# Modulation vectors formed by TensorE in four column groups from blocks of 256 rows by 1024 columns, in a two-layer trunk on one core

## The chip, the cores and the metric

One core of a Trainium2 chip runs the whole program. The metric is the device time of one execution in microseconds (us), lower is better. Engines are named as the profile names them: PE is TensorE's matmul, PEld its weight load, DVE is VectorE, ACT is ScalarE, POOL is GpSimd and SP the engine that issues most transfers.

## The reference, cut to what matters

One inference step of a backbone of two layers over 640 tokens (one context request of 128, one latent request of 512), all in float32. Each layer begins with a modulation by a conditioning vector:

```python
mod = (jax.nn.silu(cond) @ lp["ada_w"] + lp["ada_b"])[:, None, :]
sh_a, sc_a, gt_a, sh_m, sc_m, gt_m = jnp.split(mod, 6, axis=-1)
h = x * (1 + sc_a) + sh_a
```

`ada_w` is 1024 by 6144, so `mod` has six vectors of 1024 numbers, for each of two conditioning vectors (`c` for latent tokens, `c_ctx` for context tokens). Then follow one input projection, three token mixers (gated linear attention, chunked gMLP, windowed attention with 8 heads), their merge by sigmoid gates, an output projection, a LayerNorm, and a mixture of 16 experts of which each token takes two. Vectors 0 and 1 (shift and scale of `h`) are needed at a layer's start, vectors 2 to 5 after its merge.

## The kernel before, in words

The program is written out by hand for each engine. `build_tables` lists, for each layer, the PSUM jobs in the order in which PE fills them; they go round four slots of PSUM, and PE may fill job n only when job n-4 has been moved out by ACT or DVE (`wait_slot`). It lists the weight blocks too (at most 128 rows by 2048 numbers, 1 MB), which SP loads into a ring of six places; a place is loaded again when the job named beside the block is filled.

Stages of a layer, in time: the start or boundary (features are normalised and modulated), projections, linear attention (jobs `o`, moved by ACT), then the attention and merge stage, the output projection with LayerNorm and router (jobs `y`, `h2T`, `lg`), and the experts.

**The attention and merge stage.** A loop over 20 units `u` (one query tile and two heads each): PE computes scores (jobs `s`), DVE and ACT the softmax, PE transposes the weights (`pT`) and multiplies by the values (`pv`, moved by DVE at L1922). Beside it go 24 merge steps `m`, each a gate projection (job `gate`, 32 matmul records of 320 columns), a branch projection (job `proj`, 16 records) and a modulation block. Steps 0 to 15 lie in the loop over units, steps 16 to 23 behind it, alone. Layer 0 has a modulation block in all 24 steps (the last eight are for vectors 0 and 1 of layer 1), layer 1 in the first 16: 40 blocks in all. The first two vectors of layer 0 are made at the start of the program, by PE, in four column groups (L655): for each of the eight row tiles four matmuls, each with a weight of 32 columns (two conditioning columns and 30 zeros, `cond_pad`) over 512 columns of `ada_w`, into partitions 32j to 32j+31 of PSUM.

**A modulation block before** is 1024 rows by 256 columns of `ada_w`. DVE multiplies it row by row with the conditioning and adds over the eight row tiles (`row_sums`, L547 and L549, called from `conditioned`): 16 instructions for two sums of 128 by 256, in `acc`. PE then adds over the partitions: for vectors 2 to 5 by two matmuls with a weight of 32 ones (`modulation`), moved by DVE onto the bias that POOL has loaded (`staged`, 33 by 256) and stored by POOL to `mod_rows` in DRAM; for vectors 0 and 1 of the next layer by four matmuls of two columns (`column_sums`, L558), moved by DVE into `mod3` (`first_mod`, L564). PE waits at L1266 for DVE's sums. A float32 matmul stands in the trace as two records, and so does its weight load.

**Around it.** Behind step 23 DVE adapts `mod` (L1960 and the three lines behind it), then waits for `merged` and prepares the LayerNorm rows (some 13 us); POOL waits for `merged` and for the last modulation block and then loads `x3` back (L996), for which DVE waits before it moves the first `y` job.

Of the kernel before, what the change touches and what calls it, by code (L numbers as in the profile page):

```python
# [38 lines left out]
MOD_FIRST, MOD_ALL = 8, 24  # L39
# [49 lines left out]

def mod_beside(m):  # L90

    return (MOD_FIRST + m) % MOD_ALL

MERGE_STEPS = 24
GROUP = 32
STAGED = GROUP + 1
# [23 lines left out]
def build_tables(l):  # L120
# [56 lines left out]
    def gate(m):  # L177
        half, n, q = merge_step(m)
        if q % 2 == 0:
            block(("mg", half, n, q // 2), ("gate", half, n, q + 1))  # L180
            block(("wb", half, n, q // 2), ("proj", half, n, q + 1))
        b = mod_beside(m)
        if modulated(l, m):
            block(("ada", b), ("mod", b))
        job("A", "gate", half, n, q)

    def branch(m):
        job("D", "proj", *merge_step(m))
        if modulated(l, m):
            job("D", "mod", mod_beside(m))  # L190
# [122 lines left out]
def build_program(nc, A):  # L313

    with ExitStack() as ctx:
# [41 lines left out]
        staged = [ar[0:STAGED, 11264 + 256 * i:11520 + 256 * i] for i in range(2)]  # L357
# [24 lines left out]
        acc = [xr[:, 1280 + 512 * i:1792 + 512 * i] for i in range(2)]  # L382
# [46 lines left out]
        class Layer:  # L429

            def __init__(self, l):
# [18 lines left out]
                self.acc_ready = sem("acc_ready")  # L450
# [89 lines left out]
        def row_sums(step, block, sums):  # L540

            w = block.rearrange("p (k c) -> p k c", k=KD)
            for k in range(KD):
                for c in range(2):
                    out, scalar = sums[:, 256 * c:256 * (c + 1)], cs[:, KD * c + k:KD * c + k + 1]
                    if k == 0:
                        last = nc.vector.tensor_scalar(out, w[:, k, :], scalar, None, ALU.mult)  # L547
                    else:
                        last = nc.vector.scalar_tensor_tensor(out=out, in0=w[:, k, :], scalar=scalar, in1=out, op0=ALU.mult, op1=ALU.add)  # L549
                if k < KD - 1:  # L550
                    step(last)
            return last

        def column_sums(ps, sums):

            for ct in range(2):
# [3 lines left out]
            return last  # L560

        def first_mod(b, ps):

            return nc.vector.tensor_tensor(mod3[:, 2 * b:2 * b + 2, :], ps[:, 0:4].rearrange("p (f c) -> p f c", c=2),  # L564
                                           vec[:, V_NEXT + 2 * b:V_NEXT + 2 * b + 2].unsqueeze(2).to_broadcast([P, 2, 2]), ALU.add)

# [21 lines left out]
        def vector_loads(l):  # L588
# [3 lines left out]
            if l < DEPTH - 1:  # L592
                yield vst[V_NEXT:V_ADA, :], A["ada_b"][l + 1, 0:2 * D].rearrange("(r c) -> r c", c=P)
# [213 lines left out]
        def layer(block, l, was, on):  # L807
# [4 lines left out]
            def block_source(l, name):  # L812
                kind = name[0]
                if kind == "ada":
                    return A["ada_w"][next_layer if name[1] < MOD_FIRST else l, :, 256 * name[1]:256 * (name[1] + 1)].rearrange("(k p) c -> p k c", p=P)
# [117 lines left out]
            def _(pool):  # L933
# [35 lines left out]
                def bias_load(b):  # L969

                    pool.dma_start(staged[b % 2], A["ada_b"][l, 256 * b:256 * (b + 1)].partition_broadcast(STAGED)).then_inc(on.mod_staged[b % 2], 16)

                pool.wait_ge(on.states_in, 4)
                for b in range(MOD_FIRST, MOD_FIRST + 2):
                    bias_load(b)
                for b in range(MOD_FIRST, MOD_ALL):
                    on.wait_moved(pool, ("mod", b))
                    pool.dma_start(mod_rows[b // 4 - 2, :, 256 * (b % 4):256 * (b % 4 + 1)], staged[b % 2][0:STAGED:GROUP, :]).then_inc(on.mod_staged[b % 2], 16)  # L978
                    if b + 2 < MOD_ALL:
                        pool.wait_ge(on.mod_staged[b % 2], 16 * (2 * ((b - MOD_FIRST) // 2) + 2))  # L980
                        bias_load(b + 2)
                for staged_rows in on.mod_staged:
                    pool.wait_ge(staged_rows, 16 * (MOD_ALL - MOD_FIRST))
# [11 lines left out]
                on.wait_moved(pool, ("mod", MOD_FIRST - 1 if l < DEPTH - 1 else MOD_ALL - 1))  # L995
# [46 lines left out]
            def _(pe):  # L1042
# [44 lines left out]
                pe.wait_ge(on.vectors_in, 16 * (6 if l < DEPTH - 1 else 5))  # L1087
# [175 lines left out]
                def modulation(m, b):  # L1263

                    ps = on.wait_slot(pe, ("mod", b))
# [14 lines left out]
                def branch(m):  # L1280
# [10 lines left out]
                    if modulated(l, m):  # L1291
                        modulation(m, mod_beside(m))

                for u in range(UNITS // 2):
# [47 lines left out]
                for t in range(T + 1):  # L1342
                    for cb in range(4 if t < T else 0):
# [5 lines left out]
                        last.then_inc(on.filled, 1)  # L1349
                    for key in router_order(t):  # L1350
# [363 lines left out]
            def _(dve):  # L1714
# [36 lines left out]
                def modulation(b):  # L1751
                    ps = on.wait_filled(dve, ("mod", b))
                    if b < MOD_FIRST:
                        moved(first_mod(b, ps))
                        return
                    dve.wait_ge(on.mod_staged[b % 2], 16 * (2 * ((b - MOD_FIRST) // 2) + 1))
                    if b // 4 - 2 == 2:
                        moved(V.scalar_tensor_tensor(out=staged[b % 2], in0=ps[0:STAGED, 0:256], scalar=1.0, in1=staged[b % 2], op0=ALU.add, op1=ALU.add))
                    else:
                        moved(tt(staged[b % 2], ps[0:STAGED, 0:256], staged[b % 2], ALU.add))  # L1760
# [131 lines left out]
                def conditioned(m):  # L1892

                    b = mod_beside(m)
                    row_sums(step, on.wait_block(dve, ("ada", b)), acc[b % 2]).then_inc(on.acc_ready, 1)

                def gated(m):
# [17 lines left out]
                    if modulated(l, m):  # L1915
                        modulation(mod_beside(m))
# [6 lines left out]

                for u in range(UNITS // 2):
# [17 lines left out]
                    if gate_beside(u) is not None:  # L1942
                        conditioned(gate_beside(u))
# [8 lines left out]
                for m in range(MERGE_LATE, MERGE_STEPS):  # L1952
                    if modulated(l, m):
                        conditioned(m)
# [3 lines left out]
                if l < DEPTH - 1:  # L1958
                    on.wait_moved(dve, ("mod", MOD_FIRST - 1))
# [263 lines left out]
```

## Time and profile before

| | |
|---|---|
| time, median of 3 runs | 2102.02 us (2101.32 to 2102.88) |
| span of the profiled execution | 2100.0 us |
| PE busy | 2010.4 us, 96% |
| PEld busy | 1348.4 us, 64% |
| DVE busy | 964.4 us, 46% |
| ACT busy | 486.3 us, 23% |
| chain that ended last | PE 83%, DMA 8%, DVE 6% |
| granted TensorE clock, mean | 0.982 |

Busy time is the union of an engine's instructions; PE's ends are modelled, so pitches are read from starts. In a row of a timeline the columns are start in us, length in us, engine, line and operation, what is written from what, the shape and the number of records, and in brackets the engine's idle time before it with what ended it.

### The profile page before, as it was taken

The numbers are of one execution on the slowest core, as the hardware profiler recorded it, in microseconds if no ns is written. First come the engines' busy times: TensorE is split into PE (matmuls) and PEld (weight loads), VectorE is DVE, ScalarE is ACT, GpSimd is POOL, SyncE is SP. The second block draws the span as 40 slices with busy tenths as digits, with TensorE's granted clock in tenths as the row PEclk, the third lists the DMA queues.
The fourth block names the chain that finished last, engine by engine and source line by source line (L and its number), as shares of the span: only waits on it lengthen the run. The fifth ranks groups of instructions, "written<-read, shape, count | busy, mean of one in ns | idle before, by whom it ended". The sixth has DMA issues, their size and how long they took to land.

```text
span 2100.0 us, 25029 instructions
## 1 busy us (share of the span) xinstructions
PE 2010.4 (96%) x9957; PEld 1348.4 (64%) x9957; DVE 964.4 (46%) x2068; ACT 486.3 (23%) x778; POOL 140.3 (7%) x198
## 2 busy tenths in 40 slices
PE   6999999999999998999889999999999999999995
PEld 3787776677767786333457877766677677853333
DVE  1136118667766776111172350286677316651116
ACT  1241103433420001111143411134334200101112
POOL 2000000000010003000030000000000000020001
PEclk8999999999999999999999999999999999989998
DMA  9691112324243515998671111124232422369994
GB/s 371 217 333 48 33 51 72 126 90 141 74 163 128 211 54 206 357 365 331 250 267 60 61 50 32 50 73 143 82 133 72 170 81 100 119 229 355 368 341 171
DMA packets 169509, 345.31 MB, mean 164 GB/s; under 512 B 10865, under 2 KB 124081, under 8 KB 159729
## 3 DMA queue, kind: packets, MB, share of 16 engines
q1 hardware_dynamic: 141712, 248.97, 33.5%
q0 software_dynamic: 21024, 72.00, 9.3%
q10 hardware_dynamic: 6656, 22.71, 2.7%
q8 instruction: 83, 1.36, 0.3%
q14 instruction: 34, 0.27, 0.0%
HBM read 286.17 MB, written 60.10 MB: 165 GB/s over the span
## 4 chain that ended last, share of the span: by engine, by line
PE 83%; DMA 8%; DVE 6%; ACT 1%; issue 1%; POOL 1%; SPq 0%; POOLq 0%; DVEq 0%; ACTq 0%
PE PS L1044 78%; DMA store<-in_expert_w_up_dram 4%; PE PS L1048 4%; DMA ar<-in_ada_w_dram 1%; DVE ar L1725 1%; DMA mg<-rows_h,idxi 1%; DMA xr<-out_y_dram 1%; DVE xr L549 1%; ACT store L1514 0%; POOL rows L1016 0%; DMA mg<-rows,posi 0%; DVE store L1725 0%; ACT ar L1514 0%; DMA store<-rows,posi 0%; PE PS L558 0%
## 5 line engine op out<-in xcount | busy, mean ns | idle before, releaser
L1044 PE MATMUL PS<-store 128*128 128x320 f32 (+2 forms) x4192 | 1102.0, 424 | 2.6 <-DVE ar L1725 1.7
L1044 PEld LDWEIGHTS PS<-store 128*128 128x128 f32 (+1 forms) x4192 | 780.7, 189 | 297.1 <-issue 19.1
L1044 PE MATMUL PS<-store,mg 128*64 (+2 forms) x2152 | 499.1, 536 | 22.1 <-DMA store<-in_expert_w_up_dram 12.3
L1044 PEld LDWEIGHTS PS<-store,mg 128*64 128x64 f32 (+1 forms) x2152 | 233.6, 155 | 236.7 <-issue 211.9
L549 DVE SCALAR_TENSOR_TENSOR xr<-store,cs,xr 128x256 f32<-128x256 f32 x560 | 246.7, 482 | 10.0
L1514 ACT ACTIVATE xr<-PS 128x256 f32<-128x256 f32 (+1 forms) x108 | 56.1, 525 | 554.8 <-PE PS L1044 554.8
L1514 ACT ACTIVATE ar<-PS 128x640 f32<-128x640 f32 (+4 forms) x131 | 86.8, 694 | 373.1 <-PE PS L1048 188.9
L1725 DVE TENSOR_TENSOR mg<-PS,mg 128x256 f32<-128x256 f32 x33 | 14.0, 425 | 317.4 <-ACT mg L1514 317.4
L1514 ACT ACT_TABLE_LOAD x112 | 143.7, 1283 | 2.0
L1725 DVE TENSOR_TENSOR ar<-PS,xr 128x640 f32<-128x640 f32 x32 | 26.4, 825 | 153.2 <-PE PS L1044 153.2
L1514 ACT ACTIVATE mg<-PS 128x256 f32<-128x256 f32 x66 | 25.4, 384 | 241.6 <-PE PS L1044 223.3
L1048 PEld LDWEIGHTS PS<-const,mg 128*128 128x128 f32 x386 | 41.5, 140 | 55.0 <-issue 50.3
L1725 DVE TENSOR_TENSOR ar<-PS,const 128x512 f32<-128x512 f32 x32 | 22.1, 690 | 94.2 <-PE PS L1044 93.9
L602 PE MATMUL PS<-const 128*128 128x128 f32 x346 | 51.4, 318 | 10.9 <-ACTq L1711 8.1
L1048 PE MATMUL PS<-const,mg 128*128 128x128 f32 x386 | 57.8, 282 | 4.1 <-DMA mg<-rows_h,idxi 3.8
L978 POOL DMA_DIRECT2D mod_rows<-ar x32 | 17.8, 555 | 651.6 <-DVE store L1922 337.9
L1514 ACT ACTIVATE ar<-ar,sm 128x513 f32<-128x513 f32 (+2 forms) x80 | 55.9, 699 | 12.6 <-DVE sm L1934 12.2
L602 PEld LDWEIGHTS PS<-const 128*128 128x128 f32 x346 | 48.9, 169 | 13.5 <-issue 9.8
L1934 DVE CUSTOM_DVE_ANT_0 ar<-PS,const,sink 128x512 f32<-128x512 f32 (+2 forms) x80 | 56.9, 716 | 0.0
L1514 ACT ACTIVATE store<-PS 128x512 f32<-128x512 f32 (+1 forms) x36 | 22.2, 639 | 125.7 <-PE PS L1044 117.4
L1725 DVE TENSOR_TENSOR mg<-ar 128x640 f32<-128x640 f32 x16 | 12.5, 822 | 76.9 <-ACT er L1514 76.9
L1044 PE MATMUL PS<-ar,store 64*128 64x256 f32 (+1 forms) x352 | 43.6, 369 | 2.9 <-DVE ar L1725 1.6
(249 smaller groups left out, 1408.1 us busy)
## 6 DMA issues: line engine op xcount, KB each, us to landing
store<-in_w_in_dram SPq DMA_DIRECT2D x50, 1024.0 KB, 7.3
store<-in_ada_w_dram SPq DMA_DIRECT2D x43, 1024.0 KB, 5.0
store<-in_expert_w_gate_dram SPq DMA_DIRECT2D x33, 1024.0 KB, 8.5
store<-in_expert_w_up_dram SPq DMA_DIRECT2D x33, 1024.0 KB, 10.8
store<-in_expert_w_down_dram SPq DMA_DIRECT2D x33, 1024.0 KB, 5.6
rows<-const POOLq DMA_DIRECT2D x2, 8960.0 KB, 36.4
rows<-ar ACTq DMA_DIRECT2D x33, 512.0 KB, 8.9
mg<-rows SPq DMA_DIRECT2D x27, 512.0 KB, 11.9
```

What stands on the lines that cost most here:

```text
L549: last = nc.vector.scalar_tensor_tensor(out=out, in0=w[:, k, :], scalar=scalar, in1=out, op0=ALU.mult, op1=ALU.add)
L602: nc.tensor.transpose(ps[:, 0:P], ident, ident)
L978: pool.dma_start(mod_rows[b // 4 - 2, :, 256 * (b % 4):256 * (b % 4 + 1)], staged[b % 2][0:STAGED:GROUP, :]).then_inc(on.mod_staged[b % 2] ...
L1044: return nc.tensor.matmul(out, lhsT, rhs, start=start, stop=stop, skip_group_check=True)
L1048: return nc.tensor.transpose(out, in_, ident[0:n, 0:n])
L1514: return nc.scalar.activation(out, in_, func, **kw)
L1725: return V.tensor_tensor(out, a, b, op)
L1934: moved(V.tensor_tensor_reduce(out=pbuf[i % 4][:, 0:keys], in0=ps[:, 0:keys], in1=mask_of(n), scale=-(HD ** -0.5), scalar=own, op0=ALU.add ...
```

## The change

A modulation block becomes 256 rows by all 1024 columns of one vector; a vector is four such blocks (`part` 0 to 3), still one block per merge step. `row_sums`, `column_sums`, `first_mod` and DVE's `conditioned` go. PE multiplies the block itself: two row tiles times four column groups, eight matmuls with a weight of 32 columns from `cond_wide` over 256 columns, into one PSUM job. DVE adds each job to `mod_acc` (128 by 256; two copies), which POOL has filled with the bias by four loads a vector. POOL stores a finished vector by two transfers. Vectors 0 and 1 of the next layer are turned by two PE transposes each (jobs `turn`) and copied to `mod3`: vector 0 at step 21, vector 1 behind the four `y` jobs of tile 0. The adaptation of `mod` moves from the end of the merge behind `residual(0)` in that stage. New at the head of the attention stage: DVE waits for the last `o` job, fills `cond_wide` by two copies, and PE waits for them (`cond_ready`) ahead of its first scores.

```diff
 def mod_beside(m):
 
-    return (MOD_FIRST + m) % MOD_ALL
+    return (2 + m // MOD_PARTS) % VECTORS, m % MOD_PARTS
...
+TURNED_BESIDE = 21
...
     for t in range(T + 1):
         for cb in range(4 if t < T else 0):
             job("D", "y", t, cb)
+        if t == 0 and l < DEPTH - 1:
+            job("D", "turn", 1)
...
-        acc = [xr[:, 1280 + 512 * i:1792 + 512 * i] for i in range(2)]
+        cond_wide = xr[:, 1280:1280 + 32 * KD]
...
-            for k in range(KD):
-                for c in range(2):
-                    out, scalar = sums[:, 256 * c:256 * (c + 1)], cs[:, KD * c + k:KD * c + k + 1]
-                    if k == 0:
-                        last = nc.vector.tensor_scalar(out, w[:, k, :], scalar, None, ALU.mult)
-                    else:
-                        last = nc.vector.scalar_tensor_tensor(out=out, in0=w[:, k, :], scalar=scalar, in1=out, op0=ALU.mult, op1=ALU.add)
...
-                for c in range(2):
-                    last = nc.tensor.matmul(ps[:, 2 * ct:2 * ct + 2], sums[:, 256 * c + P * ct:256 * c + P * (ct + 1)],
-                                            cst("pick")[:, c:c + 2], start=c == 0, stop=c == 1, skip_group_check=True)
...
+                def bias_load(v):
+
+                    for j in range(4):
+                        bias = A["ada_b"][l + 1 if v < 2 else l, D * v + 256 * j:D * v + 256 * (j + 1)]
+                        pool.dma_start(mod_acc[v % 2][32 * j:32 * (j + 1), :], bias.partition_broadcast(32)).then_inc(on.mod_staged[v % 2], 16)
...
-                on.wait_moved(pool, ("mod", MOD_FIRST - 1 if l < DEPTH - 1 else MOD_ALL - 1))
+                on.wait_moved(pool, ("mod",) + LAST_MOD[l])
                 pool.dma_start(x3, y_out.rearrange("(t p) d -> p t d", p=P)).then_inc(on.x_back, 16)
...
-                    pe.wait_ge(on.acc_ready, m + 1)
-                    if b < MOD_FIRST:
-                        last = column_sums(ps, acc[b % 2])
-                    else:
-                        for c in range(2):
-                            last = mm(ps[GROUP * c:GROUP * (c + 1), 0:256], cst("ones")[:, 0:GROUP], acc[b % 2][:, 256 * c:256 * (c + 1)], True, True)
+                def modulation(v, part):
+
+                    ps = on.wait_slot(pe, ("mod", v, part))
+                    w = view(on.wait_block(pe, ("ada", v, part)), 2)
+                    for k in range(2):
+                        for j in range(4):
+                            last = mm(ps[32 * j:32 * (j + 1), 0:256], cond_wide[:, 32 * (2 * part + k):32 * (2 * part + k + 1)],
+                                      w[:, k, 256 * j:256 * (j + 1)], k == 0, k == 1)
+                    last.then_inc(on.filled, 1)
+
+                def vector_turned(v):
+
+                    on.wait_moved(pe, ("mod", v, MOD_PARTS - 1))
+                    ps = on.wait_slot(pe, ("turn", v))
+                    for h in range(2):
+                        last = turn(ps[:, P * h:P * (h + 1)], mod_acc[v % 2][:, P * h:P * (h + 1)])
                     last.then_inc(on.filled, 1)
...
+                pe.wait_ge(on.cond_ready, 1)
                 for u in range(UNITS // 2):
...
+                on.wait_moved(dve, ("o", PAIRS - 1, T - 1))
+                step(V.tensor_copy(cond_wide, cst("att_mask")[:, 0:2 * P]))
+                V.tensor_copy(cond_wide.rearrange("p (k m) -> p m k", k=KD)[:, 0:2, :], cs[:, :].rearrange("p (c k) -> p c k", c=2))\
+                    .then_inc(on.cond_ready, 1)
...
-                    if gate_beside(u) is not None:
-                        conditioned(gate_beside(u))
...
-                if l < DEPTH - 1:
-                    on.wait_moved(dve, ("mod", MOD_FIRST - 1))
+                def next_modulation():
+
+                    vector_turned(1)
+                    on.wait_moved(dve, ("turn", 1))
...
                     if t < T - 1:
                         residual(t)
+                    if t == 0 and l < DEPTH - 1:
+                        next_modulation()
```

## Rows read from the trace of the kernel before

**Rows 1.** The page: busy time by engine, the chain by engine.

```profile
PE 2010.4 (96%) x9957; PEld 1348.4 (64%) x9957; DVE 964.4 (46%) x2068; ACT 486.3 (23%) x778; POOL 140.3 (7%) x198
...
PE 83%; DMA 8%; DVE 6%; ACT 1%; issue 1%; POOL 1%; SPq 0%; POOLq 0%; DVEq 0%; ACTq 0%
```

**Rows 2.** Busy time by stretch: stretch, length, PE, PEld, DVE, ACT, POOL, granted clock.

```profile
313.00:612.00 299.00, 297.53 (x1528) 205.93 (x1526) 216.98 (x557) 120.60 (x188) 16.59 (x30) 1.00 0.31 102
...
1655.00:1750.00 95.00, 94.90 (x352) 66.80 (x352) 11.60 (x15) 6.21 (x8) 4.21 (x8) 1.00 0.34 117
```

**Rows 3.** PE's waits, 313 to 716 us: in total, times, longest.

```profile
PE PS L1044 <- DVE mg L1725: 1.0, 1, 1.0
PE PS L1044 <- DVE store L1922: 0.8, 3, 0.4
PE PS L1044 <- DVE ar L1725: 0.8, 1, 0.8
```

**Rows 4.** Groups on DVE: count, busy us, mean ns, idle before.

```profile
L549 DVE SCALAR_TENSOR_TENSOR xr<-store,cs,xr 128x256 f32<-128x256 f32 x560 | 246.7, 482 | 10.0
...
L547 DVE TENSOR_SCALAR xr<-store,cs 128x256 f32<-128x256 f32 x80 | 24.4, 347 | 0.0
...
L1725 DVE TENSOR_TENSOR ar<-PS,ar 128x256 f32<-128x256 f32 x40 | 16.8, 420 | 23.7 <-PE PS L1044 22.6 <-DMA xr<-out_y_dram 0.4
```

**Rows 5.** Timeline at the start: four column groups, PE and its weight loads.

```profile
17.32 1.92 PE L655 MATMUL PS<-mg,ar 128*32 128x512 f32 x16
...
17.77 0.13 PEld L655 LDWEIGHTS PS<-mg,ar 128*32 128x32 f32 x4 [0.30 <-issue]
18.20 0.13 PEld L655 LDWEIGHTS PS<-mg,ar 128*32 128x32 f32 x4 [0.30 <-issue]
```

**Rows 6.** Timeline of step 0 in layer 0, and the wait after step 1.

```profile
323.81 4.47 PE L1044 MATMUL PS<-store 128*128 128x320 f32 x16
...
328.21 0.63 PE L1044 MATMUL PS<-xr,const 128*32 128x256 f32 x4
...
328.76 0.44 PE L1048 MATMUL PS<-const,ar 128*128 128x128 f32 x2
...
329.46 0.41 DVE L1725 TENSOR_TENSOR ar<-PS,ar 33x256 f32<-33x256 f32 x1
...
330.01 0.49 PE L1044 MATMUL PS<-ar,store 64*128 64x128 f32 x4 [0.81 <-DVE ar L1725]
...
346.93 0.49 PE L1044 MATMUL PS<-ar,store 64*128 64x128 f32 x4 [0.22 <-DVE store L1922]
```

**Rows 7.** Timeline near the end of layer 0's merge: column sums between projections.

```profile
689.71 10.39 PE L1044 MATMUL PS<-store 128*128 128x320 f32 x38
...
699.94 0.95 PE L558 MATMUL PS<-const,xr 128*128 128x2 f32 x8
...
700.75 13.17 PE L1044 MATMUL PS<-store 128*128 128x320 f32 x48
```

**Rows 8.** Timeline at layer 0's first scores, and a small copy at the start.

```profile
313.05 0.39 PE L1044 MATMUL PS<-ar,store 64*128 64x128 f32 x4
313.27 0.38 ACT L1514 ACTIVATE xr<-PS 128x256 f32<-128x256 f32 x1 [18.57 <-PE PS L1044]
...
8.42 0.18 DVE L671 COPY ar<-cs 128x16 f32<-128x16 f32 x1 [0.36 <-ACT cs L614]
```

**Rows 9.** Timeline of the output projection's first two tiles in layer 0.

```profile
716.43 0.87 POOL L996 DMA_DIRECT2D xr<-out_y_dram  x1 [99.37 <-DVE mod L564]
...
730.12 0.42 DVE L1725 TENSOR_TENSOR ar<-PS,ar 128x256 f32<-128x256 f32 x1 [0.38 <-DMA xr<-out_y_dram]
...
730.60 14.08 PE L1044 MATMUL PS<-store,mg 128*128 128x256 f32 x64 [0.83 <-DVE ar L1725]
731.04 0.42 DVE L1725 TENSOR_TENSOR ar<-PS,ar 128x256 f32<-128x256 f32 x1
...
740.77 1.28 DVE L1984 SCALAR_TENSOR_TENSOR xr<-xr,st,ar 128x1024 f32<-128x1024 f32 x1
```

More of the change, by code:

```diff
@@ L38 @@
 UNITS = T * HEADS
-MOD_FIRST, MOD_ALL = 8, 24
+VECTORS, MOD_PARTS = 6, 4
 RING = 6
@@ L88, in key_tiles, with mod_order @@
     return local + cached if n == 1 else cached + local
+def mod_order(l):
+    return [(2 + n) % VECTORS for n in range(VECTORS if l < DEPTH - 1 else VECTORS - 2)]
 def mod_beside(m):
-    return (MOD_FIRST + m) % MOD_ALL
+    return (2 + m // MOD_PARTS) % VECTORS, m % MOD_PARTS
 MERGE_STEPS = 24
-GROUP = 32
-STAGED = GROUP + 1
+LAST_MOD = {0: (1, MOD_PARTS - 1), 1: (VECTORS - 1, MOD_PARTS - 1)}
+TURNED_BESIDE = 21
 def modulated(l, m):
@@ L183, in gate @@
         if modulated(l, m):
-            block(("ada", b), ("mod", b))
+            block(("ada",) + b, ("mod",) + b)
         job("A", "gate", half, n, q)
@@ L189, in branch @@
         if modulated(l, m):
-            job("D", "mod", mod_beside(m))
+            job("D", "mod", *mod_beside(m))
+        if m == TURNED_BESIDE and l < DEPTH - 1:
+            job("D", "turn", 0)
     for u in range(UNITS // 2):
@@ L355, in build_program @@
         mod3 = mod[:, :].rearrange("p (f c) -> p f c", c=2)
-        staged = [ar[0:STAGED, 11264 + 256 * i:11520 + 256 * i] for i in range(2)]
+        mod_acc = [ar[:, 11264 + 256 * i:11520 + 256 * i] for i in range(2)]
         lng = br[:, 5120:5632]
@@ L449, in __init__ @@
                 self.vectors_in, self.gates_in, self.mixer_in, self.router_in = (sem(n) for n in ("vectors_in", "gates_in", "mixer_in", "router_in"))
-                self.acc_ready = sem("acc_ready")
+                self.cond_ready = sem("cond_ready")
                 self.softplus, self.decay_ready, self.exp_ready, self.qk_ready = (
@@ L814, in block_source @@
                 if kind == "ada":
-                    return A["ada_w"][next_layer if name[1] < MOD_FIRST else l, :, 256 * name[1]:256 * (name[1] + 1)].rearrange("(k p) c -> p k c", p=P)
+                    rows = slice(256 * name[2], 256 * (name[2] + 1))
+                    return A["ada_w"][next_layer if name[1] < 2 else l, rows, D * name[1]:D * (name[1] + 1)].rearrange("(k p) c -> p k c", p=P)
                 if kind == "win":
@@ L1291, in branch @@
                     if modulated(l, m):
-                        modulation(m, mod_beside(m))
+                        modulation(*mod_beside(m))
+                    if m == TURNED_BESIDE and l < DEPTH - 1:
+                        vector_turned(0)
+                pe.wait_ge(on.cond_ready, 1)
                 for u in range(UNITS // 2):
@@ L1749, in first_equal, with modulation, vector_turned @@
                     return V.scalar_tensor_tensor(out=out, in0=run, scalar=1.0, in1=eq, op0=ALU.is_equal, op1=ALU.mult)
[L1751 to L1758, printed above, removed]
-                    else:
-                        moved(tt(staged[b % 2], ps[0:STAGED, 0:256], staged[b % 2], ALU.add))
+                def modulation(v, part):
+                    ps = on.wait_filled(dve, ("mod", v, part))
+                    sums = mod_acc[v % 2]
+                    if part == 0:
+                        dve.wait_ge(on.mod_staged[v % 2], 96 * (mod_order(l).index(v) // 2) + 64)
+                    else:
+                        on.wait_moved(dve, ("mod", v, part - 1))
+                    if part == 0 and v == 4:
+                        moved(V.scalar_tensor_tensor(out=sums, in0=ps[:, 0:256], scalar=1.0, in1=sums, op0=ALU.add, op1=ALU.add))
+                    else:
+                        moved(tt(sums, ps[:, 0:256], sums, ALU.add))
+                def vector_turned(v):
+                    ps = on.wait_filled(dve, ("turn", v))
+                    moved(V.tensor_copy(mod3[:, 8 * v:8 * v + 8, :].rearrange("p (j h) c -> p h j c", h=2),
+                                        ps[:, 0:256].rearrange("p (h j m) -> p h j m", h=2, j=4)[:, :, :, 0:2]))
                 if l:
@@ L1915, in gated @@
                     if modulated(l, m):
-                        modulation(mod_beside(m))
+                        modulation(*mod_beside(m))
+                    if m == TURNED_BESIDE and l < DEPTH - 1:
+                        vector_turned(0)
                 def values_moved(m):
@@ L2017, in _ @@
                         residual(t)
+                    if t == 0 and l < DEPTH - 1:
+                        next_modulation()
                     for key in router_order(t):
```

46 lines of the change are left out of this document (13 added, 33 removed).

## The prediction

> **What bounds the kernel now.** The page first: TensorE is busy 96% of the span, VectorE 46%, and the chain that ended last is 83% TensorE and 6% VectorE [rows 1]. So VectorE's busy time is not a price; the question is where VectorE holds TensorE up. The change lies in the attention and merge stages, so the stretches come next: in the 299 us of steps 0 to 15 of layer 0 TensorE is busy 297.53 and VectorE 216.98 [rows 2]. VectorE has 82 us to spare there, with the row sums in. Then TensorE's waits from 313 to 716 us: those for VectorE sum to 2.6 us, of which 1.0 is the wait for the last merged row at the stage's end [rows 3]. Layer 1 has the same pattern of waits in its steps 0 to 15. The row sums, 246.7 + 24.4 = 271 us of VectorE [rows 4], therefore hide almost wholly behind TensorE, and taking them away can return at most these waits. All that TensorE gets to do in addition is paid in full.
>
> **What TensorE does for a block now.** A full-width float32 record of 320 columns has a pitch of (699.94 - 689.71)/38 = 0.269 us [rows 7], or 0.84 ns a column; 256 columns give 0.215. In step 0 the projection's 16 records should end at 323.81 + 16 x 0.269 = 328.11; the block of ones starts at 328.21 and the next work at 328.76 [rows 6]. It costs 0.65 us: 0.10 to enter, 0.55 for four records in two waves (two groups at once), leaving included. The column sums cost 700.75 - 699.94 = 0.81 us [rows 7].
>
> **What it will do.** The new block is 16 records of 256 columns with weights of 32 columns, two row tiles and four groups. The nearest rows are those of the program's start, where the same loop (row tiles outside, four groups inside) runs over 512 columns: 16 records in 1.92 us, with weight loads in fours at 17.77 and 18.20 [rows 5]. A wave of four records thus takes 0.43 us, what one record of 512 columns takes alone (512 x 0.84 ns): the four groups run at once, and the weights for a later wave load (0.13 us) while one streams. With 256 columns a wave is 0.215 us, still more than the 0.13 of its loads. So the new block has four waves where the ones have two: 0.65 + 2 x 0.215 = 1.08 us.
>
> The Trainium skill speaks against this: "TensorE: Matmul & The Clock Gate", Part 3, says that weight loads overlap with running matmuls only when the row groups differ, and here all four groups share all rows. By it the loads of a block's last three waves would stand open. The trace disagrees: at the start loads with all rows in use begin every 0.43 us, the time of the streaming alone [rows 5].
>
> Term by term, TensorE's path:
> - Steps 0 to 15 of both layers: 32 blocks x 0.43 = +13.8 us.
> - Part of it falls into waits. In step 0 the scores wait for the modulation to be moved: VectorE gets to it at 329.46, late from row sums and rotation, and TensorE goes on at 330.01 [rows 6]. Without row sums VectorE is free, so the end of the new block decides: its last wave starts near 328.21 + 3 x 0.215 = 328.86 and ends 0.63 - 0.215 = 0.42 later [rows 6], the addition takes 0.42 [rows 4] and the hand-over 0.14 (329.87 to 330.01 now): 329.84. That is 0.17 earlier rather than 0.43 later, a relief of 0.6. The three waits for a values copy (L1922, 0.8 together [rows 3], one of them in [rows 6]) lie behind the modulation's addition too: filled 0.43 later, but no more queued behind a late one, they shrink by some 0.24 each. Per layer 1.3, in both 2.6 us: -2.6.
> - Steps 16 to 22 of layer 0: entering and leaving narrow mode, which the column sums didn't need, is in the 1.08; against 0.81 that is +0.27 x 7 = +1.9. Step 23 costs nothing: TensorE waits 1.0 us there for VectorE's merge [rows 3], which covers 0.27; without this cover, 0.3.
> - Turning vector 0 at step 21: two transposes, four records of 0.11 (the rate of 128 columns) = +0.4.
> - The wait for `cond_ready`, twice. TensorE has its first scores start at 313.05, before ACT has moved the last `o` job (313.27 to 313.65) [rows 8]. Now VectorE waits for that, copies 256 columns (not in the trace; between 0.18, the copy of 16 columns [rows 8], and 0.42, an addition of 256 columns from PSUM [rows 4]; I take 0.35, that of the scalar product on the same 256 columns from SBUF [rows 4]), then 16 columns (0.18), with hand-overs of 0.05, 0.05 and 0.14: TensorE starts near 314.4. +1.35 each, +2.7; between 1.0 and 1.6 each by the copy and the hand-overs. Nothing covers it: behind the waiting TensorE are the scores and the gate projection, and the gates need no wait; behind the waiting VectorE are only the scores.
> - Output projection of layer 0. POOL's load of `x3` waits for the last modulation job, now an addition of 0.42 instead of 0.16: 0.25 later. VectorE waited 0.38 for it already [rows 9], and the adaptation of `mod` that leaves VectorE (about 1 us) brings nothing, since this load ends last. Then the new job `turn` stands in the round of four: TensorE's second tile, which could start at 730.60 when the first `y` job was moved [rows 9], first turns and must now have the second moved (731.04 + 0.42 + 0.25), so it starts at 731.8. Its three first jobs of 3.44 last to 742.1. The fourth needs `turn` moved, and VectorE does this only behind `residual(0)`, which ends at 742.05 [rows 9] + 0.25; with the copy (0.25) TensorE goes on at 742.65. Before, the four ended at 730.60 + 13.75 = 744.35, now at 742.65 + 3.44 = 746.1: +1.8. From here TensorE is the slower engine in this stage, so it is not returned.
> - At nothing: VectorE's additions (40 x 0.42 = 17 us against 271 removed), POOL's bias loads (hidden by two or more steps of 17 us), the blocks' transfers (as many, as large, as early).
>
> Sum: 13.8 - 2.6 + 1.9 + 0.4 + 2.7 + 1.8 = +18.0 us on the profiled span of 2100.0. The median is 2.0 above this span and I keep that: 2102.0 + 18.0 = 2120.0 us, 0.86% more.
>
> **Rivals.**
> 1. Weight loads stand open. Of four waves three pay 0.13 us [rows 5]: 40 x 3 x 0.13 = +15.6, so 2135.5 us. Against it: the pitch of 0.43 at the start. For it: the shorter wave leaves only 0.08 of slack. The skill's rule on row groups, above, would give this.
> 2. The groups don't run at once. 16 records in a row x 0.215 = 3.44 instead of 0.88 us, + 40 x 2.56: 2222 us. Against it: both the start and the ones [rows 5, 6].
> 3. Faster: VectorE's row sums slow TensorE in SBUF itself, unseen as waits. They cover 271 us; from a slowing of 6.6% (18.0 us) there the change breaks even, and at 10% it gives 2120.0 - 27 = 2093 us. Against it: records of 320 columns have a pitch of 0.269 with row sums beside them [rows 7] and (94.90 - 0.16)/352 = 0.269 in layer 1's last steps without any [rows 2].
> 4. No change: the longer blocks fall into slack that the busy times don't show (ends of matmuls are modelled). This needs 14 of the 18 us; the next starts follow directly on the block [rows 6], so I see room for the counted waits alone. Some 2104 us.
> 5. Waits grow beyond the sum: `turn` and `cond_ready` cost twice what I give them: +4.5, so 2124.5, inside the range.
>
> **How the numbers follow.** Forecast with rival 5: 0.87; rival 1: 0.06; rival 2: 0.02; rival 3: 0.02; rival 4: 0.03. The range goes by the terms' bounds. Low: the two waits of 0.8 vanish in both layers (-3.2), steps 16 to 22 at 0.1 each (all of entering and leaving hidden), the waits for `cond_ready` at 0.5 each (the copies overlap each other and ACT's end), the output projection at 0.5 (transposes alone): 13.8 - 3.2 + 0.7 + 0.4 + 1.0 + 0.5 = +13.2: 2115; with the spread of the runs (2.0 us wide) some 2114. High: no relief, 0.43 for each of steps 16 to 22, twice the waits' 1.1 for `cond_ready`, 3.5 for the output projection: 13.8 + 3.0 + 0.4 + 4.4 + 3.5 = +25.1: 2127. I give 2114 to 2127. A measurement tells about 0.2% (4.2 us) from no change: slower 0.95, same 0.03, faster 0.02.
>
> **What would show it.** In the trace after: block records that start in fours, waves 0.215 us apart, 1.08 us from projection to next work; VectorE's busy time near 964 - 271 + 17 = 710 us; TensorE idle 1.35 us ahead of each layer's first scores, for VectorE; the second tile's fourth `y` job waiting for the turned vector. Wrong would be: waves of 0.34 (rival 1), one record at a time (rival 2), projections with a pitch under 0.269 (rival 3), or any new wait in the merge steps.

## The result and the profile after

The changed kernel takes 2121.59 us (median of 4 runs, 2118.82 to 2124.84), the kernel before 2102.45 beside it. The ratio on record is 1.0084 with a 95% interval of 1.0070 to 1.0098: slower, by 0.84%. The two medians alone differ by 19.1 us (0.91%), which lies inside this interval; below, differences in us are always between medians. The forecast was 2120.0 in a range of 2114 to 2127. The profiled execution has a span of 2122.3 us.

The page of the changed kernel, the lines that answer to [rows 1]; then its busy time by stretch (stretch, length, PE, PEld, DVE, ACT, POOL, granted clock), which answers to [rows 2]:

```profile
PE 2026.4 (95%) x10409; PEld 1352.3 (64%) x10409; DVE 703.8 (33%) x1434; ACT 486.2 (23%) x778; POOL 134.2 (6%) x190
...
PE 85%; DMA 8%; DVE 4%; issue 1%; ACT 1%; POOL 1%; SPq 0%; DVEq 0%; ACTq 0%; POOLq 0%
```

```profile
314.00:621.00 307.00, 305.28 (x1725) 210.64 (x1724) 105.77 (x288) 120.57 (x188) 12.61 (x24) 1.00 0.30 100
```

VectorE lost 261 us of work, TensorE gained 16, and the span grew by 22. In steps 0 to 15 of layer 0 VectorE is now busy a third of the time, and the stretch is longer all the same.

PE's timeline of the changed kernel at layer 0's first scores, then a modulation block (step 0) with the scores behind it, the values and first record of step 16, and the first two tiles of the output projection. Starts are what is read; a row's length and count end where the window that was asked for ends.

```profile
313.99 0.71 PE L1027 MATMUL PS<-mg,ar 64*128 64x128 f32 x8
315.81 0.49 PE L1027 MATMUL PS<-ar,store 64*128 64x128 f32 x4 [1.10 <-DVE xr L1926]
...
331.06 1.07 PE L1027 MATMUL PS<-store,xr 128*32 128x256 f32 x16
332.06 0.44 PE L1031 MATMUL PS<-const,ar 128*128 128x128 f32 x2
332.77 0.49 PE L1027 MATMUL PS<-ar,store 64*128 64x128 f32 x4 [0.27 <-DVE ar L1720]
...
621.61 0.81 PE L1027 MATMUL PS<-store 128*128 128x320 f32 x2 [0.39 <-DVE store L1922]
...
726.96 14.08 PE L1027 MATMUL PS<-store,mg 128*128 128x256 f32 x64 [0.77 <-DVE mg L1720]
741.83 0.41 PE L1031 MATMUL PS<-const,ar 128*128 128x128 f32 x2 [0.79 <-DVE ar L1720]
742.65 14.39 PE L1027 MATMUL PS<-store,mg 128*128 128x256 f32 x64 [0.41 <-DVE ar L1720]
```

The kernel before at the last linear attention job, at the same mark of step 16 and at the first output job:

```profile
312.50 0.71 PE L1044 MATMUL PS<-mg,ar 64*128 64x128 f32 x8
...
612.65 4.58 PE L1044 MATMUL PS<-store 128*128 128x320 f32 x16 [0.39 <-DVE store L1922]
...
715.69 14.08 PE L1044 MATMUL PS<-store,mg 128*128 128x256 f32 x64 [0.99 <-DVE mg L1725]
```

Read the marks as distances. The scores start 1.82 us after the last linear attention job begins, where it was 313.05 - 312.50 = 0.55: +1.27. The block takes 332.06 - 331.06 = 1.00 us to the next work, where the ones took 0.55 [rows 6]. From the first scores to step 16's first projection record behind the values: 621.61 - 315.81 = 305.80 now, 612.65 - 313.05 = 299.60 before, +6.20; the same +6.20 in layer 1. From there to the first output job: 726.96 - 621.61 = 105.35, before 715.69 - 612.65 = 103.04, +2.31. The output projection of tile 0 starts its second tile 15.69 us behind its first instead of 14.91 [rows 9] and this tile is 14.39 instead of 14.08 long: +1.1. The whole output projection, from its first to its last record's start, takes 77.34 us instead of 76.25 (77.39 and 76.33 in r2_changed_again and r1_before_again).

### The profile page after: what moved, and what is told of

It reads as the page before. It is cut to its first block, busy times and chain, and to the rows that moved or that the text cites. A ratio compares the mean times of both kernels' runs of the same rounds, so it can differ in the third digit from the quotient of the medians.

```text
span 2122.3 us, 25292 instructions
## 1 busy us (share of the span) xinstructions
PE 2026.4 (95%) x10409; PEld 1352.3 (64%) x10409; DVE 703.8 (33%) x1434; ACT 486.2 (23%) x778; POOL 134.2 (6%) x190
## 4 chain that ended last, share of the span: by engine, by line
PE 85%; DMA 8%; DVE 4%; issue 1%; ACT 1%; POOL 1%; SPq 0%; DVEq 0%; ACTq 0%; POOLq 0%
PE PS L1027 80%; PE PS L1031 4%; DMA store<-in_expert_w_up_dram 4%; DMA ar<-in_ada_w_dram 1%; DMA mg<-rows_h,idxi 1%; DVE ar L1720 1%; DMA store<-rows,posi 1%; DMA xr<-out_y_dram 1%; PE PS L581 1%; POOL rows L999 0%; ACT store L1509 0%; DVE xr L782 0%; DVE xr L783 0%; DMA rows<-ar 0%; ACT xr L700 0%
## 5 line engine op out<-in xcount | busy, mean ns | idle before, releaser
L962 POOL DMA_DIRECT2D mod_rows<-ar x16 | 9.1, 571 | 744.9 <-DVE store L1922 497.0
L1720 DVE TENSOR_TENSOR mg<-PS,xr 128x640 f32<-128x640 f32 x16 | 13.2, 825 | 97.1 <-PE PS L1027 97.1
L2145 DVE COPY mg<-PS 128x1024 f32<-128x1024 f32 x35 | 42.9, 1225 | 7.3 <-PE PS L1031 4.4
## 6 DMA issues: line engine op xcount, KB each, us to landing
mg<-rows SPq DMA_DIRECT2D x27, 512.0 KB, 12.6
```

Source lines behind the costliest of these rows:

```text
L962: pool.dma_start(mod_rows[v - 2, cond, :].rearrange("(j c) -> j c", j=4), mod_acc[v % 2][cond:P:32, :])\
L1720: return V.tensor_tensor(out, a, b, op)
L2145: moved(V.tensor_copy(xgT[s % 2], ps.rearrange("p (k s) -> p k s", k=KD)))
```

## The experiments

Kernels that leave part of the modulation out (e3, e4 and e6) send tokens to other experts: their profiles load 40, 37 and 38 blocks of each kind of expert weights where both whole kernels load 33. Their total times, 2204.4, 2158.0 and 2182.7 us, lie outside everything that their expectations name, and cannot answer the question; I read the stages of layer 0 ahead of the experts instead. e1, e2, e5, e6 and r1 are single executions. One number carries most of it, the length of steps 0 to 15 of layer 0, from the first scores to step 16's record as above. It came out the same to 0.01 us in two profiles of the kernel before and in two of the changed one. The expectations give this length as 298.9 and 305.1 us, 0.7 less than my marks do (299.60 and 305.80); their difference is the same.

**e1_cond_early.** The conditioning columns in a free place, filled early:

```diff
-        cond_wide = xr[:, 1280:1280 + 32 * KD]
+        cond_wide = ar[:, 8832:8832 + 32 * KD]
...
-                on.wait_moved(dve, ("o", PAIRS - 1, T - 1))
+                on.wait_filled(dve, ("kcT",))
```

(the two copies stand ahead of the linear attention now)

> The changed kernel with the conditioning columns (cond_wide) in a place that is free since the keys of the cache were turned, and filled behind the mixers' gating, long before the attention stage. Theory (each added wait and wave is paid on TensorE's path): the first scores follow the last linear attention job by 0.1 us instead of 1.37 us in both layers, all later stages shift by as much, about 2.5 us less in all than the changed kernel (2119 us). Rival (the wait is absorbed by slack later in the stage): the gap closes, but the last step of the stage ends where it did, time as the changed kernel, 2121.6 us.

PE's timeline:

```profile
312.93 0.71 PE L1027 MATMUL PS<-mg,ar 64*128 64x128 f32 x8
313.48 0.39 PE L1027 MATMUL PS<-ar,store 64*128 64x128 f32 x4
...
619.18 4.04 PE L1027 MATMUL PS<-store 128*128 128x320 f32 x14 [0.40 <-DVE store L1927]
```

The distance is 0.55 again, so the wait cost 1.27 us in each layer. The steps behind it take 305.70, 0.10 less than in the changed kernel: nothing was absorbed there. In layer 0 the output projection then took 77.61 us instead of 77.34, since the return of `x3` landed 0.26 later behind its first record, so a part came back in this profile. One run took 2120.63 us beside 2104.02 before, 16.6 more, where the changed kernel was 19.1 more. That fits the 2.5 us expected, but a single run is too coarse for them; the stages tell.

**e2_turn_early.** Vector 1 is copied behind the four jobs of tile 0:

```diff
                     step(last)
+                    if t == 0 and l < DEPTH - 1:
+                        vector_turned(1)
...
                 def next_modulation():
-                    vector_turned(1)
                     on.wait_moved(dve, ("turn", 1))
```

> The changed kernel with VectorE copying the turned vector 1 directly behind the four output jobs of tile 0 instead of behind the residual. Theory (the fourth job of tile 1 waits for this copy by the round of four slots): the 0.3 us by which tile 1's jobs are longer goes, tile 1 still starts 0.8 us late since it needs the second job moved; 0.3 us less by the stage's end, which the total time can't tell. Rival (the whole 1.1 us of this stage is VectorE's later copy and adaptation): tile 1 starts at its old distance too, 1.1 us less.

PE's timeline:

```profile
726.91 14.08 PE L1027 MATMUL PS<-store,mg 128*128 128x256 f32 x64 [0.78 <-DVE mg L1720]
...
742.75 14.08 PE L1027 MATMUL PS<-store,mg 128*128 128x256 f32 x64 [0.42 <-DVE ar L1720]
```

The second tile is 14.08 us long again instead of 14.39, so its fourth job did wait for this copy. It started 15.84 us behind the first, no earlier than without this edit (15.69), and the whole stage to its last output record shrank from 77.34 to 77.18 us: 0.16, of the 0.3 expected. The transfer of `x3` that the first job waits for landed 0.14 later than in the profile of the changed kernel and took the rest. The rival (1.1 us) is out.

**e3_one_row_tile.** Two waves a block instead of four, all else as it was:

```diff
-                    for k in range(2):
+                    for k in range(1):
...
-                                      w[:, k, 256 * j:256 * (j + 1)], k == 0, k == 1)
+                                      w[:, k, 256 * j:256 * (j + 1)], True, True)
```

> The changed kernel with only the first of the two row tiles of each modulation block multiplied (the second half of each block's product is left out): two waves a block instead of four, everything else (transfers, bias loads, additions, waits) unchanged. Theory (TensorE's waves are the cost): 0.43 us less in each of 40 blocks, -17.2 us, of which up to 2 come back as waits in steps 0 to 3: 2104 to 2107 us. Rival (the cost lies in the additions, the bias loads or the shape of the transfers): within 3 us of the changed kernel, 2119 to 2124 us.

```profile
313.86 0.49 PE L1027 MATMUL PS<-ar,store 64*128 64x128 f32 x4 [1.10 <-DVE xr L1926]
...
613.47 4.57 PE L1027 MATMUL PS<-store 128*128 128x320 f32 x16 [0.39 <-DVE store L1922]
```

PE's timeline: steps 0 to 15 take 299.61 us, 6.19 less than with four waves and the same as the kernel before (299.60). The transfers, the bias loads, the additions over 128 rows and the waits are all still there; only the waves went. So the 6.2 us per layer are TensorE's two added waves. It is 6.2 and not 16 x 0.43 = 6.9, since a part falls into waits: TensorE's four waits in steps 0 to 3 sum to 1.22 us here and to 0.62 with four waves.

**e4_no_row_sums.** The kernel before, seven eighths of the row sums left out:

```diff
-            for k in range(KD):
+            for k in range(1):
```

> The kernel before with seven of the eight row tiles of each block's sums left out on VectorE (a part of the modulation is missing): some 240 us of VectorE's work gone, TensorE's work unchanged. Theory (the sums were hidden but for waits of 1 to 1.5 us a layer): -1 to -3 us, 2099.5 to 2101.5 us. Rival (VectorE's sums slow TensorE in SBUF without a wait): -16 us at the 6.6% of the break-even, -24 us at 10%: 2078 to 2087 us.

```profile
312.53 0.39 PE L1039 MATMUL PS<-ar,store 64*128 64x128 f32 x4
...
611.78 4.57 PE L1039 MATMUL PS<-store 128*128 128x320 f32 x16 [0.39 <-DVE store L1917]
```

PE's timeline: 299.25 us instead of 299.60. From 313 to 612 us VectorE is busy 113.07 us instead of 216.98 [rows 2]; taking these 104 us away bought 0.35 us. The rival that VectorE slows TensorE in SBUF would have shortened it by 6 us or more; it is refuted. Even the 1 to 1.5 us a layer that the theory gave was too much for this kernel. Only the wait in step 0 shrank, from 0.81 us to 0.46: the modulation's addition now stands right behind VectorE's 0.82 us addition of the projection. The other waits stayed at 0.22, 0.22, 0.22 and 0.39.

**e5_groups_outside.** The same 16 records in another order:

```diff
-                    for k in range(2):
-                        for j in range(4):
+                    for j in range(4):
+                        for k in range(2):
```

> The changed kernel with the two loops of a block swapped: the four column groups outside, the two row tiles inside, the same 16 records in another order. Theory A (matmuls start in program order, and a group's second row tile waits for its first): of the eight matmuls only neighbours of different groups overlap, five steps of 0.43 us instead of two, +1.3 us a block, steps 0 to 15 of layer 0 some 20 us longer than the changed kernel's 305.1 us. Theory B (each group has its own order): waves as before, 305.1 us.

```profile
329.17 1.09 PE L1027 MATMUL PS<-store,xr 128*32 128x256 f32 x16
330.19 0.44 PE L1031 MATMUL PS<-const,ar 128*128 128x128 f32 x2
```

PE's timeline: the block takes 1.02 us against 1.00. The records still start in fours, 0.216 us apart, spread over 40 ns instead of 20. Steps 0 to 15 take 306.19, 0.39 more, where 16 x 0.02 makes 0.32. Theory A gave 20 us more and is refuted; four groups run at once in either order.

**e6_narrow_waves.** Half the columns to a wave:

```diff
-                            last = mm(ps[32 * j:32 * (j + 1), 0:256], cond_wide[:, 32 * (2 * part + k):32 * (2 * part + k + 1)],
-                                      w[:, k, 256 * j:256 * (j + 1)], k == 0, k == 1)
+                            last = mm(ps[32 * j:32 * (j + 1), 128 * k:128 * (k + 1)], cond_wide[:, 32 * (2 * part + k):32 * (2 * part + k + 1)],
+                                      w[:, k, 256 * j:256 * j + 128], True, True)
```

> The changed kernel with 128 columns per matmul instead of 256 (each row tile multiplies one half of the block's columns; the sum over row tiles is left out, so the modulation is not the reference's): the same 16 records and weight loads a block, half the streaming. It asks how near the loads are to deciding. If a load of 0.11 to 0.13 us must be over before its wave starts and only one is loaded ahead: waves 0.13 us apart. If loads never decide: 0.107 us apart, and a block is 0.43 us shorter than the changed kernel's 1.09, steps 0 to 15 of layer 0 at 298.9 us. If loads stand open behind each wave: 0.107 + 0.13 = 0.24 us apart, no shorter than now.

```profile
328.21 0.65 PE L1027 MATMUL PS<-store,xr 128*32 128x128 f32 x16
328.78 0.44 PE L1031 MATMUL PS<-const,ar 128*128 128x128 f32 x2
```

Its weight loads:

```profile
328.21 0.38 PEld L1027 LDWEIGHTS PS<-store,xr 128*32 128x32 f32 x16 [0.44 <-issue]
```

PE's timeline: the block takes 0.57 us, 0.43 less than with 256 columns, so a wave is 0.107 us shorter, as the streaming of 128 columns less at 0.84 ns a column makes it. The pitch of the later waves is 0.109 us, though a load of 32 columns still takes 0.11 from its start to its end, and all 16 loads are over after 0.38 us. Loads didn't decide even at half the width of the change. That settles rival 1 with a margin.

**h1_sums_per_vector.** If TensorE's waves are what costs and VectorE's sums are hidden, the blocks of 256 rows have another use: VectorE adds the four blocks of a vector into two sums of 128 by 1024, and TensorE adds over the partitions once a vector.

```diff
+                    for k in range(2):
+                        for c in range(2):
+                            out, at = vector_sums[c], KD * c + 2 * part + k
...
+                                last = V.scalar_tensor_tensor(out=out, in0=w[:, k, :], scalar=cs[:, at:at + 1], in1=out, op0=ALU.mult, op1=ALU.add)
...
-                    for k in range(2):
+                    for c in range(2):
                         for j in range(4):
-                            last = mm(ps[32 * j:32 * (j + 1), 0:256], cond_wide[:, 32 * (2 * part + k):32 * (2 * part + k + 1)],
-                                      w[:, k, 256 * j:256 * (j + 1)], k == 0, k == 1)
+                            last = mm(ps[32 * j:32 * (j + 1), 0:256], place[:, 1 - c:33 - c], vector_sums[c][:, 256 * j:256 * (j + 1)], c == 0, c == 1)
```

`place` is a column of ones between zeros, so that each conditioning lands in its own row; a block's place in the ring is free when VectorE has added it.

> The changed kernel with the row sums back on VectorE, but over a whole vector: each block of 256 rows by 1024 columns is added on VectorE (four instructions of 1024 columns) into two sums of 128 by 1024, and TensorE adds these over the partitions once a vector, in four column groups and four waves, 10 times in all instead of 40 blocks of either kernel. No wait for conditioning columns; vector 1 copied early behind tile 0. Theory (only TensorE's waves and waits are paid, VectorE's sums are hidden): the 32 blocks of ones at 0.65 us and 7 column sums at 0.81 go (-26.5 us), 9 vectors at 1.08 come (+9.7), two turns and the later second tile (+0.4 and +0.9): about -15.5 us against the kernel before, 14 to 17 us. Rival (VectorE's sums, longer per instruction, come late for TensorE or slow it): less than 8 us gained, with waits of TensorE for the sums in the trace.

2093.02 us (2090.22 to 2095.38) beside 2103.07: 0.9946, interval 0.9934 to 0.9959. It beats both kernels, by 10 us instead of the 14 to 17 expected. PE's timeline of its marks and of the second tile, and PE's waits from 312 to 720 us (total, times, longest):

```profile
313.75 0.39 PE L1036 MATMUL PS<-ar,store 64*128 64x128 f32 x4
...
608.90 14.26 PE L1036 MATMUL PS<-store 128*128 128x320 f32 x52 [0.39 <-DVE store L1946]
...
707.11 14.08 PE L1036 MATMUL PS<-store,mg 128*128 128x256 f32 x64 [0.78 <-DVE mg L1727]
723.02 0.41 PE L1040 MATMUL PS<-const,ar 128*128 128x128 f32 x2 [1.83 <-DVE ar L1727]
723.84 1.35 PE L1036 MATMUL PS<-store,mg 128*128 128x256 f32 x5 [0.42 <-DVE ar L1727]
```

```profile
PE PS L1036 <- DVE mg L1727: 1.6, 2, 0.8
PE PS L1036 <- DVE store L1946: 1.4, 3, 0.5
```

Steps 0 to 15 take 295.15, 4.45 less than before in each layer, where -16 x 0.65 + 4 x 1.08 = -6.1 was expected. Two reasons show. The waits for the values copy grew from 0.8 [rows 3] to 1.4: with a job less in a step the scores come nearer to the copies in the round of four slots. (The first of the two waits of 0.8 for `mg` is not new: at 330.04 us it takes the place of the 0.81 for the modulation [rows 6]; the second is the one at the stage's end.) And a block of ones shared its entry into narrow mode with the values behind it: where no block stands between, the change of mode costs 0.10 all the same. In the kernel before, at step 16:

```profile
602.45 8.78 PE L1044 MATMUL PS<-store 128*128 128x320 f32 x32
611.16 1.09 PE L1044 MATMUL PS<-ar 128*64 128x128 f32 x16
```

602.45 + 32 x 0.269 = 611.06, and the narrow records start at 611.16. So a block away with values behind it is worth 0.55 and not 0.65. That is so in 11 of the 12 steps that lost theirs, which makes the other 1.1 us. Steps 16 to 23 gave 4.8 us (98.21 from mark to mark against 103.04), where seven column sums less a vector and a turn make 4.2. The output projection gave 1.8 back, since the first job waits for the return of `x3`, 2.0 us here instead of 0.38 [rows 9]: the second tile starts 723.84 - 707.11 = 16.73 us behind the first, before 14.91.

**h2_split_return.** The same with the return of `x3` in two parts:

```diff
+                pool.wait_ge(on.bra_ready, GLA_H)
+                pool.dma_start(x3[:, 3:T, :], y_out[3 * P:TOK, :].rearrange("(t p) d -> p t d", p=P)).then_inc(on.x_back, 16)
                 pool.wait_ge(on.merged, KD)
                 on.wait_moved(pool, ("mod",) + LAST_MOD[l])
-                pool.dma_start(x3, y_out.rearrange("(t p) d -> p t d", p=P)).then_inc(on.x_back, 16)
+                pool.dma_start(x3[:, 0:3, :], y_out[0:3 * P, :].rearrange("(t p) d -> p t d", p=P)).then_inc(on.x_back, 16)
...
-                dve.wait_ge(on.x_back, 16)
+                dve.wait_ge(on.x_back, 32)
```

> The kernel with sums per vector (label h1_sums_per_vector), with the return of x3 split: tiles 3 and 4, whose place is free since the heads were gated, are loaded during the merge, and only tiles 0 to 2 (1.5 MB instead of 2.5) behind it. Theory (the second tile of layer 0's output projection waits for this transfer, 2.0 us in the profile of that kernel): the first job is moved when VectorE's preparation ends, some 13.0 us behind the first output job's start instead of 15.3; the second tile starts 1.5 to 2 us earlier, the total is 1.5 to 2.5 us less, 11.5 to 14 us less than the kernel before. Rival (the transfer is bound by its start and the expert loads beside it, not by its size): no change.

DVE's timeline, its last preparation and first moved job; then PE's second tile:

```profile
719.12 0.69 DVE L2006 TENSOR_SCALAR ar<-ar 128x1024 f32<-128x1024 f32 x1
719.85 0.42 DVE L1729 TENSOR_TENSOR ar<-PS,ar 128x256 f32<-128x256 f32 x1
```

```profile
706.47 14.08 PE L1038 MATMUL PS<-store,mg 128*128 128x256 f32 x64 [0.77 <-DVE mg L1729]
721.25 14.08 PE L1038 MATMUL PS<-store,mg 128*128 128x256 f32 x64 [0.42 <-DVE ar L1729]
```

No wait for the transfer is left: the first job is moved 13.4 us behind the first output record (15.3 in h1_sums_per_vector, 14.4 before [rows 9]), the second tile starts 14.78 behind instead of 16.7, and the stage is 1.95 us shorter, inside the 1.5 to 2 expected. In the total, 2090.88 (2089.72 to 2093.99) beside 2103.44 is 0.9938 (0.9924 to 0.9952): 12.6 us faster than the kernel before. It isn't told from h1_sums_per_vector by its time, whose interval it overlaps.

**e7_changed_mended.** The changed kernel with e1's, e2's and h2's edits together.

> The changed kernel with its added waits taken away: conditioning columns filled early, vector 1 copied early, return of x3 split as in h2_split_return. Theory (of the 18 us the two waits at the first scores are 2.5 and the output projection's part 1.1, the rest is TensorE's waves): 3.5 to 5 us less than the changed kernel, still 13 to 15 us slower than the kernel before. Rival (the waits were the larger part): within 8 us of the kernel before.

2118.33 us beside 2103.44: 1.0067 (1.0051 to 1.0083), so 14.9 us slower than the kernel before, where the changed kernel was 19.1 slower. The two intervals overlap, so the totals alone don't separate the two kernels; the stages do. The scores start 0.55 us behind the last linear attention job, steps 0 to 15 take 305.70 us, steps 16 to 23 take 105.35 and the output projection 76.12: 2 x 1.27 + 2 x 0.10 + 1.22 = 4.0 us less than the changed kernel, of the 3.5 to 5 expected. Against the kernel before, 2 x 6.10 + 2.31 - 0.13 = 14.4 us are left. With the waits at the scores and in the output projection gone, most of the loss stays. That is the share of the waves, with the changes of mode and the turn.

**r1_before_again and r2_changed_again.** Both kernels once more.

> The kernel before once more, for its stages. Theory (the experts' stage of layer 1, 189.8 us from its first to its last narrow matmul in the first profile of this kernel and 191 to 195.5 in all the others, varies with its transfers and not with the change): 190 to 195 us here, steps 0 to 15 again 298.9 us. Rival (the changed kernels lengthen this stage by 3 us): 189.8 us again.

> The changed kernel once more. Theory: experts' stage of layer 1 anywhere from 190 to 195 us, steps 0 to 15 again 305.1 us, the ratio of the times about 1.0085. Rival (the change lengthens the experts' stage): that stage over 193 us again while that of the kernel before is below 191.

The ratio was 1.0091 (1.0073 to 1.0110) this time. In four timelines, PE's first narrow record of layer 1's experts and its last group of them, in the order before, before again, changed, changed again:

```profile
1865.61 4.49 PE L1044 MATMUL PS<-store,mg 128*64 x12 [1.34 <-DVE mg L2140]
...
2049.44 6.61 PE L1044 MATMUL PS<-store,mg 128*64 x30
```

```profile
1862.02 2.79 PE L1044 MATMUL PS<-store,mg 128*64 x12 [1.25 <-DVE mg L2140]
...
2049.99 7.09 PE L1044 MATMUL PS<-store,mg 128*64 x32
```

```profile
1884.71 1.51 PE L1027 MATMUL PS<-store,mg 128*64 x6 [1.25 <-DVE mg L2145]
...
2071.49 7.09 PE L1027 MATMUL PS<-store,mg 128*64 x32
```

```profile
1884.80 1.51 PE L1027 MATMUL PS<-store,mg 128*64 x6 [1.25 <-DVE mg L2145]
...
2072.50 7.09 PE L1027 MATMUL PS<-store,mg 128*64 x32
```

The stage took 190.4, 195.1, 193.9 and 194.8 us (the expectations count to the start of the last record, 0.6 less). The same kernel before gives 190.4 and 195.1, so the 3.4 us by which it was longer in the changed kernel's profile need no cause in the change. TensorE's waits for expert weights in this stage were 4.5, 8.0, 6.7 and 6.7 us, which is most of the difference.

## Why the prediction was right, point by point

- **The sum.** The stages that the change touches are longer by 2 x 1.27 + 2 x 6.20 + 2.31 + 1.1 = 18.35 us; the sum was 18.0, and the median rose by 19.1. The profiled spans differ by 22.3, and the other 4 are the experts' stage of layer 1 (+3.4), the start (+1.5: the first projection begins at 42.65 instead of 41.17 us, and at 40.14 in r1_before_again) and small differences of the other sign.
- **VectorE's work was hidden.** Right, and more so than I said: e4_no_row_sums puts seven eighths of it at 0.35 us in a layer's steps.
- **The waves.** Right: 1.00 us from the block's start to the next work plus 0.10 to enter, against 1.08 for both. The step from the start's waves of 512 columns to 256 held, and e3_one_row_tile shows that the waves are the cost. The rule of the Trainium skill that loads overlap only across row groups ("TensorE: Matmul & The Clock Gate", Part 3) doesn't hold for these column groups: in e6_narrow_waves, waves 0.109 us apart leave no load of 0.11 us open.
- **The relief** was mis-sized: 1.3 us a layer forecast, 16 x 0.45 - 6.20 = 1.0 measured. The scores' wait after step 0 fell from 0.81 [rows 6] to 0.27 us, about as worked out. Of the three values copies to which I gave 0.24 each, those after steps 1 and 2 gave 0.18 each, and the third, the wait of 0.39 at step 16's mark, stayed as it was. After step 3 a wait that ScalarE had ended gave 0.12, which I hadn't counted.
- **The wait for `cond_ready`**: 1.35 forecast, 1.27 measured; e1_cond_early gives exactly this back. DVE's timeline of the changed kernel shows why it is a little less: the copy that the trace before lacked took 0.29, not 0.35.

```profile
315.24 0.29 DVE L1925 COPY xr<-const 128x256 f32<-128x256 f32 x1 [1.21 <-ACT xr L1509]
315.57 0.18 DVE L1926 COPY xr<-cs 128x16 f32<-128x16 f32 x1
```

- **Steps 16 to 23**: 2.3 forecast with the turn, 2.31 measured. Step 23's block was covered: TensorE's wait there fell from 0.99 to 0.77.
- **The output projection** was the term with the largest relative error: 1.8 forecast, 1.1 measured. The mechanism held (second tile late for the second moved job, its fourth job late for the turned vector), the sizes did not: the transfer of `x3` was issued 1.00 us behind the first output record instead of 0.74, as I said, but took 13.2 us instead of 13.6 and landed as early as before; and the fourth job waited 0.31 and not 0.55. The transfer varies from profile to profile: in r2, e1 and e5, which leave this stage as the changed kernel has it, the whole projection took 77.39, 77.61 and 77.68 us, so the term lies between 1.1 and 1.4.
- **Rivals.** 1 (open loads) and 2 (groups in turn) are refuted by e6 and by the block's 1.00 us, 3 by e4, 4 by the stages. Of 5 nothing is seen. The 0.13 us that rival 1 gave a load was the length of four loads that start together; one takes 0.106 to 0.110. In rival 2, four waves make 0.86 and not 0.88 us, which moves its time by 1 us.
- The total is right partly by luck: runs of the same kernel differ by 6 us here and once by 7.5, which is more than the errors of the terms, and two of these errors, the relief (0.6 too much in both layers) and the output projection (0.7 too much), cancel.

## What to carry to other kernels

When one engine is busy in 99% of a stage, price a change by that engine's instructions, modes and waits, and count what the other engines do as free up to their spare time; here moving 261 us from VectorE, which had them to spare, to TensorE as only 16 us of matmuls cost 18 us. The better use of the new block shape was the opposite one: more of the sum on the idle engine, and the last reduction done once a vector instead of once a block (h2_split_return, 2090.9 us, 0.62% faster than the kernel before). A new job in a round of PSUM slots, or one less, moves every later wait in the round: look up which job stands four places ahead, before and after.

## What the runs showed of the hardware

- Four column groups of 32 ran at once in both orders tried of their matmuls in the program: with a group's two row tiles next to each other a block took 1.02 us instead of 1.00 (e5_groups_outside). I had expected in-order starts to cost 1.3 us.
- Weight loads of 32 columns stay hidden behind waves of 128 columns, 0.109 us apart, though one such load is as long (e6_narrow_waves).
- Changing between full and narrow columns cost 0.10 us on the way in (328.11 to 328.21 in step 0 [rows 6]), and it is shared when narrow work of another kind follows. On the way out, the next full record starts 0.31 us behind the last narrow one of 256 columns (in the changed kernel's step 0), 0.10 more than that record's 0.215.
- Steps 0 to 15 repeat to 0.01 us in two profiles of each kernel, while the experts' stage of layer 1, which waits for its weights, varied by 4.7 us in the kernel before. Reading stages between marks told effects of 0.1 us that totals could not.
